# Modulation columns of an adaLN network: from a running sum with TensorE column sums to one 1024-long dot product each on VectorE

### What is the reference?

```python
def adaln(c, w, b):
    m = jax.nn.silu(c) @ w + b          # w: 1024 x 6144, per layer
    return [t[:, None, :] for t in jnp.split(m, 6, axis=-1)]

for i in range(DEPTH_2):
    shift1, scale1, gate1, shift2, scale2, gate2 = adaln(c, ada_w[i], ada_b[i])
    h = x * (1.0 + scale1) + shift1
    y = mixer_i(h)
    x = layer_norm(DN_ALPHA * x + (1.0 + gate1) * y, ...)
    h = x * (1.0 + scale2) + shift2
    y = conv_ffn(h, ...)
    x = layer_norm(DN_ALPHA * x + (1.0 + gate2) * y, ...)
```

### What does the change do?

The pieces of a side unit now hold 128 output features (one to a partition) with their 1024 inputs along the row. silu(c) lies as a row of 1024 in every partition, brought by a broadcast load. One VectorE instruction multiplies a piece with it, in place in the ring, adds up the row and starts the sum from the bias; its result is one column of the modulation vector. `product`, `finish` and all that calls them are gone. The bias columns that need the 1 of (1 + scale) or (1 + gate) get it once at the start. VectorE waits for its own count of pieces before it reads the columns. The stream has the same units in the same places.

```diff
     def pieces(self):
         for j in range(UNIT // PIECE):
-            yield self.quarter * (UNIT // PIECE) + j, self.which * PIECE, j * PIECE
+            m = self.quarter * (UNIT // PIECE) + j
+            yield m, (self.which * KD + m) * P, j * PIECE
...
-        self.ada_sum = sb("ada_sum", PIECE)
+        self.silu_c = sb("silu_c", PIECE)
...
     def take_pieces(self, dve, order):
         chip = self.chip
-        for side, j, (k, _, place) in self.pieces.get(order, ()):
-            if k == 0:
-                self.finish(dve, side.number - 1)
+        for side, j, (m, _, place) in self.pieces.get(order, ()):
             if j == 0:
                 chip.wait_loaded(dve, side.unit)
-            number = side.number * KD + k
-            if number:
-                dve.wait_ge(self.pieces_taken, number)
-            at = (side.unit % RING) * UNIT + place
-            acc, w = chip.ada_sum[:, :], chip.ring[:, at:at + PIECE]
-            if k == 0:
-                ins = dve.tensor_scalar(acc, w, chip.silu_c[:, 0:1], None, ALU.mult)
-            else:
-                ins = dve.scalar_tensor_tensor(acc, w, chip.silu_c[:, k:k + 1], acc, ALU.mult, ALU.add)
-            ins.then_inc(self.pieces_taken, 1)
-
-    def product(self, pe, number, bank):
-        chip = self.chip
-        pe.wait_ge(self.pieces_taken, (number + 1) * KD)
-        if number:
-            pe.wait_ge(self.ada_taken, number)
-        for m in range(KD):
-            ins = pe.matmul(chip.bank(bank, 1, at=m), chip.ada_sum[:, m * P:(m + 1) * P], chip.con("ones", cols=1),
-                            start=True, stop=True)
-        ins.then_inc(self.ada_ready, 1)
...
+            lead, which = divmod(side.number, 6)
+            at, col = (side.unit % RING) * UNIT + place, side.number * KD + m
+            row = chip.ring[:, at:at + PIECE]
+            dve.tensor_tensor_reduce(row, row, chip.silu_c[:, :], 1.0, chip.col(("ada_b", lead), which * KD + m),
+                                     ALU.mult, ALU.add, chip.ada[:, col:col + 1]).then_inc(self.pieces_taken, 1)
+
+    def wait_modulation(self, dve, i, last):
+        dve.wait_ge(self.pieces_taken, (6 * i + last + 1) * KD)
...
         sp.dma_start(chip.const[:, FIRST:], const_in[:, FIRST:]).then_inc(const_loaded, 16)
+        sp.dma_start(chip.silu_c[:, :], c_in.broadcast_to([P, PIECE])).then_inc(c_loaded, 16)
         for u in range(2, RING):
             chip.load_unit(sp, u)
...
+    def condition(act):
+        act.wait_ge(c_loaded, 16)
+        act.activation(chip.silu_c[:, :], chip.silu_c[:, :], ACT.Silu)
...
+        biases = chip.cols[:, ada_at:ada_at + L2 * 6 * KD].rearrange("p (n k) -> p n k", k=3 * KD)[:, :, KD:]
+        dve.tensor_scalar(biases, biases, 1.0, None, ALU.add)
...
-                for k, c, at in b.pieces():
-                    to[:, at:at + PIECE] = source[k * P:(k + 1) * P, c:c + PIECE]
+                for _, c, at in b.pieces():
+                    to[:, at:at + PIECE] = source[:, c:c + P].T
```

More of the change, by code:

```diff
@@ L326, in parameter_columns @@
         c.add(("conv_w", l), "conv_w", (l,), 3 * D_CONV // P)
-    c.add("c", "c_2", (0,), KD)
     for i in range(L2):
         c.add(("ada_b", i), "ada_b_2", (i,), 6 * KD)
+    for i in range(L2):
         for j in range(2):
@@ L431, in __init__ @@
         self.arena = sb_rounded_too("arena", ARENA, ARENA_CUTS)
-        self.silu_c = self.small[:, 144:152]
         self.lb, self.lb_rest = self.small[:, 48:56], self.small[:, 56:64]
@@ L502, in __init__ @@
         self.upper_ready, self.lower_ready, self.used = signal("upper_ready"), signal("lower_ready"), signal("chunks_used")
-        self.pieces_taken, self.ada_ready, self.ada_taken = signal("pieces_taken"), signal("ada_ready"), signal("ada_taken")
-        self.uppers = self.lowers = self.finished = 0
+        self.pieces_taken = signal("pieces_taken")
+        self.uppers = self.lowers = 0
         self.between = lambda dve, c: None
-        self.pieces, self.products, self.last_products, self.bank_of = {}, {}, {}, {}
+        self.pieces = {}
         self.unit_end = {b.unit: (b.follows if b.side else b).chunk.index
@@ L514, in __init__ @@
                     self.pieces.setdefault(at, []).append((side, j, piece))
[L515 to L518, removed]
-                    else:
-                        self.products[self.splits[at + 1].index] = side.number
     def refill(self, sp, blocks):
@@ L724, in project @@
     depth = depth or most
-    ada_bank = 3 if per == 1 else 7
     free = free or st.signals("banks_free")[0]
@@ L743, in dve_step @@
         w.dve(dve, ends[step] - 1)
-        if step:
-            w.finish_until(dve, ends[step - 1])
     @block.tensor
@@ L754, in _ @@
                 if split:
-                    if b.chunk.index in w.products:
-                        w.product(pe, w.products[b.chunk.index], ada_bank)
                     pe.wait_ge(w.lower_ready, b.chunk.order + 1)
@@ L776, in _ @@
                 ins.then_inc(w.used, 1)
-        for number in w.last_products.get(name, ()):
-            w.product(pe, number, ada_bank)
         if after:
             after(pe)
[L782 to L788, removed]
+    s = Steps(st, ready=w.used, through=through, free=free, act_step=act_step, dve_step=dve_step, last=ends[-1])
     given = epilogue(block, s, banks, steps) or ""
@@ L800, in _ @@
                 dve_step(dve, i)
-            ending(dve)
     return s
@@ L903, in _ @@
                 dve.tensor_tensor(xs[:, i, :], xs[:, i, :], banks(i)[0], ALU.add).then_inc(s["free"], 1)
-            s["ending"](dve)
             w.dve(dve, s["last"])
@@ L924, in add_and_norm, with load_inputs @@
     return lower_ready
-def load_inputs(chip, st, x_in, cols_in, const_in, positions):
-    x_loaded, first_loaded, gains_loaded, pos_loaded, cols_loaded, const_loaded = loaded = st.signals(
-        "x_loaded", "first_constants_loaded", "gains_loaded", "pos_loaded", "cols_loaded", "const_loaded")
+def load_inputs(chip, st, x_in, cols_in, const_in, positions, c_in):
+    x_loaded, first_loaded, gains_loaded, pos_loaded, cols_loaded, const_loaded, c_loaded = loaded = st.signals(
+        "x_loaded", "first_constants_loaded", "gains_loaded", "pos_loaded", "cols_loaded", "const_loaded", "c_loaded")
     @st.block.sync
@@ L952, in first_norm @@
     w, block = chip.weights, st.block
-    x_loaded, first_loaded, gains_loaded, pos_loaded, cols_loaded, const_loaded = loaded
+    x_loaded, first_loaded, gains_loaded, pos_loaded, cols_loaded, const_loaded, c_loaded = loaded
     xs = chip.x[:, :].rearrange("p (c t) -> p c t", t=T)
@@ L1026, in _, with conditioning @@
         lower_of(KD - 1)
-    return lower_ready, (angles_ready, cols_loaded, const_loaded)
-def conditioning(chip, st, angles_ready, cols_loaded, const_loaded):
+    return lower_ready, (angles_ready, cols_loaded, const_loaded, c_loaded)
+def conditioning(chip, st, angles_ready, cols_loaded, const_loaded, c_loaded):
     table = chip.cos[D_NOPE:P, :]
     logits = chip.col("lb", 0, L2 * KD).rearrange("p (l c) -> p l c", c=KD)
+    ada_at = chip.columns.at["ada_b", 0][0]
     shares = chip.small[:, 72:104].rearrange("p (l c) -> p l c", c=KD)
@@ L1041, in on_act @@
         act.activation(table, table, ACT.Sin).then_inc(cosines_ready, 1)
-        act.wait_ge(cols_loaded, 16)
-        act.activation(chip.silu_c, chip.col("c", 0, KD), ACT.Silu)
         act.wait_ge(shifted, 1)
         act.activation(shares, shares, ACT.Exp).then_inc(exps_ready, 1)
+    def condition(act):
+        act.wait_ge(c_loaded, 16)
+        act.activation(chip.silu_c[:, :], chip.silu_c[:, :], ACT.Silu)
     def on_dve(dve):
@@ L1067, in on_pe @@
         pe.wait_ge(const_loaded, 16)
-    return on_act, on_dve, bounds, on_pe, cosines_ready
+    return on_act, on_dve, bounds, on_pe, cosines_ready, condition
 def plain_project(chip, name, rhs, nk, dst):
@@ L1115, in _ @@
                     opening[0](act)
+                if opening and i == 2:
+                    opening[5](act)
                 if i == 3:
@@ L2246, in _ @@
             gates = ada_col(chip, i, 3 * j + 2, 0, KD)
+            w.wait_modulation(dve, i, 3 * j + 2)
             if first:
@@ L2268, in _ @@
                 add, scale = (ada_col(chip, following[0], 3 * following[1] + which, 0, KD) for which in (0, 1))
+                w.wait_modulation(dve, following[0], 3 * following[1] + 1)
                 dve.tensor_tensor(h_gain, gain, scale, ALU.mult)
@@ L2444, in lower_of @@
                                   ALU.subtract).then_inc(lower_ready, 1)
+            w.wait_modulation(dve, i, 1)
             for k in range(KD):
@@ L3611, in second_network, with build @@
                 MIXER_INPUTS[i + 1](chip, st, i + 1, x_ready)
-def build(nc, x_in, cols_in, const_in, stream, positions, out, groups, columns, constants, n_units):
+def build(nc, x_in, cols_in, const_in, stream, positions, c_in, out, groups, columns, constants, n_units):
     with ExitStack() as ctx:
```

(7 more changed lines are left out.)

### What did one profiled run look like?

The page is one execution under the profiler, slowest core; times in us unless marked ns, Lnnn a source line. Parts: engine busy times, 40 slices in busy tenths (PEclk is TensorE's granted clock), DMA queues, the critical chain, the costliest instruction groups (busy, mean ns, idle before and its releaser), DMA issues. The chain is left out here.

```text
span 2650.0 us, 46463 instructions
## 1 busy us (share of the span) xinstructions
PE 2450.7 (92%) x18912; PEld 2323.1 (88%) x18912; DVE 1946.1 (73%) x3284; ACT 1442.1 (54%) x2604; POOL 12.8 (0%) x20
## 2 busy tenths in 40 slices
PE   7899999988999999879998979998988999998998
PEld 6689999977989999869998879997788999877998
DVE  5476788754867886788887768886458789856885
ACT  6545565455455553656644556646464674434664
POOL 0000000000000000000000000000000000000000
PEclk8799999998999999989999989999989999989999
DMA  5123567731245577304565624573333457632452
GB/s 216 46 99 129 216 227 299 306 112 48 80 168 200 221 302 302 114 36 153 192 262 228 232 90 153 183 301 112 143 128 143 153 198 276 244 132 80 176 191 96
DMA packets 64085, 462.90 MB, mean 175 GB/s; under 512 B 7232, under 2 KB 7424, under 8 KB 8064
## 3 DMA queue, kind: packets, MB, share of 16 engines
q1 hardware_dynamic: 63872, 459.92, 46.8%
HBM read 458.85 MB, written 1.05 MB: 174 GB/s over the span
## 5 line engine op out<-in xcount | busy, mean ns | idle before, releaser
L770 PE MATMUL psum<-arena_rounded,upper_rounded 128*128 128x256 f32 (+2 forms) x5112 | 1453.1, 284 | 112.4 <-PEq L659 32.1
L771 PE MATMUL psum<-arena_rounded,upper_rounded 128*128 128x256 f32 (+2 forms) x5112 | 1439.9, 282 | 0.0
L772 PE MATMUL psum<-arena_rounded,ring_rounded 128*128 128x256 f32 (+2 forms) x5112 | 1439.8, 282 | 0.0
L770 PEld LDWEIGHTS psum<-arena_rounded,upper_rounded 128*128 128x128 f32 (+2 forms) x5112 | 975.3, 191 | 131.5 <-issue 76.4
L569 DVE TENSOR_TENSOR ring_rounded<-ring,upper_rounded 128x1024 fp32r<-128x1024 f32 (+4 forms) x958 | 839.4, 897 | 320.6 <-ACT upper_rounded L560 316.3
L560 ACT ACTIVATE upper_rounded<-ring 128x1024 fp32r<-128x1024 f32 (+4 forms) x958 | 751.1, 795 | 562.8 <-PE psum L772 483.3
L771 PEld LDWEIGHTS psum<-arena_rounded,upper_rounded 128*128 128x128 f32 (+2 forms) x5112 | 979.1, 192 | 0.7 <-issue 0.5
L772 PEld LDWEIGHTS psum<-arena_rounded,ring_rounded 128*128 128x128 f32 (+2 forms) x5112 | 976.9, 191 | 0.1
L591 DVE SCALAR_TENSOR_TENSOR ada_sum<-ring,small,ada_sum 128x1024 f32<-128x1024 f32 x168 | 214.9, 1279 | 1.3
L2366 DVE SCALAR_TENSOR_TENSOR arena<-psum,cols,arena 128x255 f32<-128x255 f32 (+1 forms) x352 | 153.3, 478 | 61.2 <-ACT arena L2333 58.1
L2333 ACT ACTIVATE arena<-psum,cols 128x256 f32<-128x256 f32 x176 | 89.3, 560 | 73.8 <-PE psum L772 73.8
(11 more groups left out here) (521 smaller groups left out, 2509.6 us busy)
## 6 DMA issues: line engine op xcount, KB each, us to landing
ring<-stream_dram SPq DMA_DIRECT2D x434, 1024.0 KB, 4.9
const<-const_dram SPq DMA_DIRECT2D x1, 1540.0 KB, 14.8
x<-x_dram SPq DMA_DIRECT2D x1, 1024.0 KB, 4.8
out_dram<-x SPq DMA_DIRECT2D x4, 256.0 KB, 2.0
cols<-cols_dram SPq DMA_DIRECT2D x1, 978.0 KB, 11.6
const<-const_dram SPq DMA_DIRECT2D x1, 67.0 KB, 4.6
pos<-positions_dram SPq DMA_DIRECT2D x1, 64.0 KB, 5.9
cols<-cols_dram SPq DMA_DIRECT2D x1, 4.0 KB, 4.3
```

Of the source, the lines that this page charges most:

```text
L770: pe.matmul(out, upper, x[0][:, b.k, :], start=(b.k == 0), stop=False)
L771: pe.matmul(out, upper, x[1][:, b.k, :], start=False, stop=False)
L772: ins = pe.matmul(out, lower, x[0][:, b.k, :], start=False, stop=(b.k == nk - 1))
```

### What were the times without the change?

| | |
|---|---|
| median of 3 runs | 2657.95 us (2648.23 to 2658.83) |
| span of the profiled execution | 2650.0 us |
| TensorE matmul busy | 2450.7 us (92%), 18912 instructions |
| TensorE weight load busy | 2323.1 us (88%) |
| VectorE busy | 1946.1 us (73%), 3284 instructions |
| ScalarE busy | 1442.1 us (54%) |
| L591, accumulation of a piece, VectorE | x168, 214.9 us, 1279 ns each |
| L601, sum over partitions, TensorE | x384, 44.3 us busy |
| weight units loaded | x434, 1 MB each |
| read from HBM | 458.85 MB, 174 GB/s over the span |

### What was predicted before the run?

The prediction took TensorE to bound the kernel where the change acts. Its terms, 2658 us less 36 for the column sums plus 2 at the start, were given as 2623 us, range 2608 to 2650 us.

### Faster or slower?

Change in run time: -0.42%.

| | before | after |
|---|---|---|
| median, 9 runs each | 2653.18 us | 2641.06 us |
| lowest and highest | 2648.23 to 2658.83 us | 2634.58 to 2650.70 us |
| span of the profiled execution | 2650.0 us | 2638.2 us |
| TensorE matmul busy | 2450.7 us, 18912 instructions | 2438.3 us, 18528 |
| VectorE busy | 1946.1 us | 1957.9 us |

The ratio after to before is 0.9958, 95% interval [0.9942, 0.9974]: 12 us or 0.4% faster, a third of the 36 us that were counted on.

What follows compares the result with a forecast made beforehand.

Steps and rivals of the forecast that it cites:

- the 36 us that were counted on: In the TensorE-bound projections: removing 24 column sums, 41 us of TensorE's order, was to take 36 us off the time.
- TensorE sets the time where the sums stood, and each sum costs 1.70 us of its order: At gates, up, down and mixers' projections: the rest waits for TensorE; each sum takes 1.70 us, 41 us for 24.
- Only 36 of the 41 us would show, since some stages wait for VectorE: Behind the first network, two or three stages also wait for VectorE or the mixer's own chain, leaving 36 us.
- The written sum, 2658 - 36 + 2: Whole kernel: 2658 us, less 36 for the sums, plus 2 at the start, given as rounded to 2623 us.
- The fused reduction at about 1.3 us, VectorE with some 17 us more to do: On VectorE: 192 fused instructions near 1.3 us, some 250 us against 233; the 17 more fall where it idles.
- the two 90 us stretches that the prediction looked at: TensorE against VectorE busy: 300 to 390 us, 85.8 and 70.6 us; 390 to 480 us, 90 and 73.3 us.
- The rival of the prediction: Fused reduction at twice the accumulation's time: VectorE from 70.6 to about 93 us, TensorE starved, near 2700 us; slower 0.06.
- 1 to 2 us lost at the start by the broadcast load and the wide silu: At the start: a half-megabyte broadcast load before the third weight unit and ScalarE's 1024-wide silu cost 1 to 2 us together.
- the three chances: Whole kernel: faster by over 0.5% 0.85, within 0.5% 0.09, slower 0.06.

### Why was the prediction right about the sums on TensorE and wrong about the time?

**The main cause of the measured outcome.** The change takes 41 us of column sums off TensorE, and loses 34.5 us of it again because it also moves the arena, the source of the moving operand, by 32 bytes against the weights: the projection matmuls, back to back before and after, step at 117.7 ns on average where they stepped at 115.5. With eight unused f32 put ahead of the arena and nothing else, the changed kernel took 2598.05 us instead of 2641.06. With the same eight put into the kernel before, it took 2680.94 us instead of 2650.17. Term by term, with the terms from the two traces: the median of 2653.2 us before, less 41.0 for the sums, plus 34.5 for the slower pace, less 5.3 for the remaining steps, is 2641.4 us.

**TensorE sets the time where the sums stood, and each sum costs 1.70 us of its order: right.** The 24 steps that held a sum became ordinary steps and give 41.0 us. Where the arena's distance from the weights is a slow one in both, the kernel with the sums and the changed one lie 39.9 us apart (2680.94 and 2641.06), nearly all of it.

**Only 36 of the 41 us would show, since some stages wait for VectorE: too careful.** The steps that neither held a sum nor ran back to back gave 5.3 us more instead of taking some back. The written sum, 2658 - 36 + 2, is also 2624 and not 2623, and it starts from the median of three runs, 5 us above that of nine.

**The fused reduction at about 1.3 us, VectorE with some 17 us more to do: right.** It takes 1280 ns over the kernel, and VectorE is busy for 11.8 us more. In the second of the two 90 us stretches that the prediction looked at, VectorE has 78.1 us of work after, against 73.3 before, and TensorE still has no gap there:

```profile
388.00:478.00 90.00, 90.00 (x769) 90.00 (x769) 78.12 (x129) 44.52 (x80) 0.00 (x0) 1.00 0.78 295
```

The rival of the prediction, a reduction at twice the time that starves TensorE, did not come about. Its price was worked out from the wrong stretch: the 18 accumulations stand in the one where VectorE was busy for 73.3 us, so they would have brought it to 96 us and not to 93; the one with 70.6 us has 7 of them.

**1 to 2 us lost at the start by the broadcast load and the wide silu: wrong in sign.** The load takes 15.2 us to land, but nothing waits for it; matmul 150 starts 2.9 us earlier than before (33.0 against 35.9 us). The silu with its table load now stands behind the first copies out of PSUM instead of ahead of them: they begin at 28.66 us and not at 30.68. That this makes the 2.9 us was not tried by itself.

**The step that failed** is the one that was never written down as a term: the sum took it that the matmuls which stay would keep their pace. The rows that it rested on showed the pace (0.12 us from one to the next) and that TensorE was without a gap, and I carried that over unchanged. Of the 41 us, 34.5 went there. That the time still fell between 2608 and 2650 us is luck: the range was not drawn for a slower pace, and of the three chances it was the one given 0.09, a change within 0.5%, that came true. The hint was in the diff, in a line outside the parts printed: `c.add("c", "c_2", (0,), KD)` leaves the parameter table, and every tensor placed behind the table moves.

**What the sums had hidden.** Before, the pace after each of the 24 sums is 117.8 ns, without exception, even where it was 113.3 ns up to the sum (so in 8 of them). With the arena at its old distance and the sums gone, matmuls at the places of 19 of these 24 go on at 113.3 to 113.5 ns. One of the sums stood at 371.3 us. The first two lines are of the kernel before, ahead of it and behind it (91 matmuls in 10 us, then 223 in 26), the third of the changed kernel with the arena put back, behind the same place (232 in 26):

```profile
361.00:371.00 10.00, 10.00 (x91) 10.00 (x90) 10.00 (x15) 5.92 (x13) 0.00 (x0) 1.00 1.01 389
374.00:400.00 26.00, 26.00 (x223) 26.00 (x222) 20.37 (x35) 14.78 (x32) 0.00 (x0) 1.00 0.62 233
367.00:393.00 26.00, 26.00 (x232) 26.00 (x231) 22.69 (x42) 15.39 (x34) 0.00 (x0) 1.00 0.69 253
```

So at that distance the removal of the sums was worth more than their own time: 52 us between the medians. The traces of these two kernels differ by 45.6 us, 40.4 at the 24 steps and 10.1 by the pace of the rest, less 4.9 in the other steps; the profiled execution with the arena put back was 8 us longer than that kernel's median.

The Trainium skill, "TensorE: Matmul & The Clock Gate", section "Back-to-back issue gap", has it that in a real stream of weight loads and matmuls the spacing is set by both together, about 81 ns for 128 columns and 131 ns for 512. The trace agrees in kind: its 256 columns step at 113.3 to 120 ns, between those two figures, and the pace changes with the distance in SBUF between the weights and the moving operand.

The Trainium skill, "SBUF — State Buffer", section "A bandwidth-pool intuition that's wrong (but worth ruling out)", gives TensorE a second, independent read port for loading weights beside that for the moving operand. Taken to mean that it does not matter where the two lie to one another, that differs from what was measured here: 32 bytes more or less between weights and moving operand are 31 to 43 us. The measurement decides. Whether it is these two reads that meet, no run here shows.

### What carries over to other kernels?

When an edit changes the size of any SBUF tensor, compare the start addresses of all tensors placed behind it, and the step between the matmuls that the edit doesn't touch, before its time is put down to its idea: here a change that is worth 52 us at the old distance kept 12 of them, for 32 bytes. Where TensorE is without a gap, the sum of busy times is not enough; put each matmul beside its twin and watch where the difference grows and shrinks. Hold the layout fixed with a gap while you measure an idea, and try a few distances between weights and moving operand as an experiment of its own.

### What did the runs show of the hardware?

The step between matmuls of 256 columns, each with a weight load of 128x128, has several values at full granted clock: 113.3, 117.3, 117.8, 118.7 ns, in two of the kernels 120 and in the kernel before with the arena moved off 118.1 to 118.5. Which of them are to be had depends on the distance between the two operands in a partition: at 110272 bytes 44 to 59% of the gapless groups go at 113.3 ns, at 109632 bytes 8%, at the three others tried (110208, 110240, 110304) none. At the old distance, whether the quick or a slow pace holds is nearly always settled at a gap and stays to the next one: in the kernel before, 61 of the 62 gapless runs of 60 or more matmuls, the longest of 1562, keep to one of the two from end to end, and a pause, such as a column sum, can end one and begin the other. It fits with this that the up projection of the last layer is one gapless run in both kernels, at 113.3 ns from 2457.4 us on in the kernel before and at 117.8 ns from 2404.8 us on in the changed one with the arena put back. What at the gap ahead of it settles the pace is not known.

Open: what in the hardware ties the two places together, and whether it is TensorE's own two reads or those of another engine that works in the ring; whether the rest by 256 or the distance itself counts, as only one distance with a rest of 192 was tried; and whether a distance exists at which every stretch is quick. The share of ring and of upper parts in it was not told apart either, as they kept their distance to one another in all runs.
